# One place a weight unit for the small pieces of attention and retention, in place of two

**Profile.** How to read it: one execution, slowest core, us unless ns; L and a number is a source line. 1 busy time by engine, 2 the same in 40 slices (tenths; PEclk the granted TensorE clock), 3 DMA queues, 4 the chain that set the end, 5 groups by cost and what they waited for, 6 DMA issues and landing times.

```text
span 982.1 us, 18692 instructions
## 1 busy us (share of the span) xinstructions
PE 973.3 (99%) x7286; PEld 954.0 (97%) x7286; DVE 633.1 (64%) x1246; ACT 396.7 (40%) x695; POOL 85.7 (9%) x140
## 2 busy tenths in 40 slices
PE   8999999999999999999999999999999999999998
PEld 7999999999999999999999999999999999999997
DVE  5545676757665633435458899535996469966772
ACT  4424533434243522223455555424543235434352
POOL 2123212112100000010003000000000000030000
PEclk9999999999999999999999999999999999999999
DMA  8434221222222232246604533521334223365221
GB/s 215 129 113 132 83 70 55 65 76 64 62 69 66 75 90 83 76 127 185 182 4 119 201 86 87 152 65 50 108 96 133 66 56 106 93 212 181 86 55 44
DMA packets 166214, 98.68 MB, mean 100 GB/s; under 512 B 14657, under 2 KB 162529, under 8 KB 165873
## 3 DMA queue, kind: packets, MB, share of 16 engines
q1 hardware_dynamic: 159904, 79.19, 28.5%
q0 software_dynamic: 4336, 16.67, 4.8%
q10 hardware_dynamic: 1888, 1.64, 0.6%
HBM read 86.79 MB, written 10.75 MB: 99 GB/s over the span
## 4 chain that ended last, share of the span: by engine, by line
PE 97%; DVE 1%; DMA 1%; SPq 1%; issue 0%; ACT 0%; DVEq 0%
PE acc L683 37%; PE acc L960 11%; PE acc L961 11%; PE acc L962 11%; PE small L960 6%; PE small L961 6%; PE small L962 6%; PE small L829 1%; PE small L875 1%; PE small L846 1%; PE small L879 1%; PE small L838 1%; DMA x_row<-in_x_sample 1%; PE small L877 1%; PE acc L791 1%; PE small L1117 1%
## 5 line engine op out<-in xcount | busy, mean ns | idle before, releaser
L683 PE MATMUL acc<-xh,whi 128*128 128x288 f32 x720 | 158.7, 301 | 0.0
L683 PE MATMUL acc<-xl,whi 128*128 128x288 f32 x720 | 153.4, 294 | 0.0
L683 PE MATMUL acc<-xh,wlo 128*128 128x288 f32 x720 | 153.4, 294 | 0.0
L1143 ACT ACTIVATE whi<-raw 128x1024 fp32r<-128x1024 f32 (+1 forms) x61 | 61.1, 1002 | 199.5 <-PE acc L683 196.4
L683 PEld LDWEIGHTS acc<-xh,whi 128*128 128x128 f32 x720 | 114.0, 188 | 5.5 <-issue 4.7
L683 PEld LDWEIGHTS acc<-xh,wlo 128*128 128x128 f32 x720 | 115.0, 188 | 0.0
L683 PEld LDWEIGHTS acc<-xl,whi 128*128 128x128 f32 x720 | 114.9, 188 | 0.0
L1961 DVE TENSOR_TENSOR wlo<-raw,whi 128x512 fp32r<-128x512 f32 (+2 forms) x93 | 81.0, 872 | 50.0 <-ACT whi L1357 34.2
L960 PE MATMUL acc<-yh,whi 128*128 128x288 f32 x360 | 107.0, 297 | 0.0
L962 PE MATMUL acc<-yh,wlo 128*128 128x288 f32 x360 | 106.1, 295 | 0.0
L1634 DVE TENSOR_TENSOR wlo<-raw,whi 128x1024 fp32r<-128x1024 f32 (+1 forms) x63 | 73.0, 1159 | 44.3 <-ACT whi L1143 43.4
(11 more groups left out here) (326 smaller groups left out, 2396.5 us busy)
## 6 DMA issues: line engine op xcount, KB each, us to landing
raw<-in_w_in SPq DMA_DIRECT2D x92, 256.0 KB, 3.2
raw<-in_w_ffn_gate SPq DMA_DIRECT2D x44, 256.0 KB, 3.5
raw<-in_w_ffn_up SPq DMA_DIRECT2D x44, 256.0 KB, 4.2
raw<-in_w_ffn_down SPq DMA_DIRECT2D x32, 256.0 KB, 3.7
res<-x_scratch POOLq DMA_DIRECT2D x16, 288.0 KB, 4.6
raw<-in_w_branch_ret SPq DMA_DIRECT2D x16, 256.0 KB, 3.0
raw<-in_w_out SPq DMA_DIRECT2D x16, 256.0 KB, 4.4
raw<-in_w_ffn_down SPq DMA_DIRECT2D x16, 192.0 KB, 4.0
```

What stands on the lines that cost most here:

```text
L683: ins = nc.tensor.matmul(acc[:, a, hf, 0:HALF], w[:, s, at:at + P], x(k)[:, hf * HALF:(hf + 1) * HALF], start=first and n == 0 and m == 0, ...
L1143: nc.scalar.activation(whi[:, s, 0:n], raw[:, s, 0:n], ACT.Copy).then_inc(hi_ready, 1)
```

**Starting point.**

- median of three runs: 983.88 us
- profiled execution: 983.8 us, span 982.1 us
- TensorE matmul busy: 973.3 us (99%)
- TensorE weight load busy: 954.0 us (97%)
- VectorE busy: 633.1 us (64%)
- ScalarE busy: 396.7 us (40%)
- GpSimd busy: 85.7 us (9%)
- chain that ended last: TensorE 97%, L683 alone 37%

**Computes.**

```python
z = h @ w_in                      # q/k/v of attention, q/k/v and gate of retention, two branch gates
# attention, 8 heads, per block of rows
s = q @ k.T * 64 ** -0.5          # masked to the window
m = max(max(s), sink); p = exp(s - m)
w = p / (sum(p) + exp(sink - m))
o_a = w @ v
# retention, 4 heads, chunkwise, carried state
intra = ((q @ k.T) * decay) @ v
cross = (q @ state) * exp(log_g * (n + 1))
state = exp(log_g * L) * state + (k * k_dec).T @ v
o_r = groupnorm(intra + cross) * silu(g_r)
merged = sigmoid(gate_a) * (o_a @ w_branch_attn) + sigmoid(gate_r) * (o_r @ w_branch_ret)
...                               # output projection, norms, SwiGLU, layer input embedding
```

**Patch.** On TensorE the pieces of place 2t-1 no longer stand behind unit t-1: they stand in the middle of unit t, directly ahead of those of place 2t. Place 11 stays behind the sixth unit. In place 7 the division of attention's second pass goes ahead of retention's C piece. On VectorE the odd places' pieces follow the split of the next weights and, in the heads, the rotation; one exception for the split of t == 1 goes. ScalarE's and GpSimd's code stays as it is, but for the order within place 7.

```diff
--- before.py
+++ after.py
@@ -123,7 +123,7 @@
     [("ret", "B", 1), ("ret", "A", 2), ("ret", "N", 1), ("att", "C", 0)],
     [("ret", "C", 1), ("att", "A", 1)],
     [("ret", "B", 2), ("ret", "A", 3), ("ret", "N", 2)],
-    [("ret", "C", 2), ("att", "N", 1)],
+    [("att", "N", 1), ("ret", "C", 2)],
     [("att", "B", 1), ("ret", "B", 3), ("ret", "A", 4), ("ret", "N", 3)],
     [("ret", "C", 3), ("att", "C", 1)],
     [("ret", "B", 4), ("ret", "N", 4), ("v", None, 0)],
@@ -909,10 +909,14 @@
 
             def six_jobs(u, j, per, i, h, b, r, slot):
 
+                def inside(t):
+                    if t > 0:
+                        pieces(2 * t - 1, h, b, r, slot)
+                    pieces(2 * t, h, b, r, slot)
+
                 for t in range(6):
-                    run_unit(unit(u + t, per, i), unit(j + t, per, i), (xh, xl),
-                             between=lambda: pieces(2 * t, h, b, r, slot))
-                    pieces(2 * t + 1, h, b, r, slot)
+                    run_unit(unit(u + t, per, i), unit(j + t, per, i), (xh, xl), between=lambda: inside(t))
+                pieces(11, h, b, r, slot)
 
             pe.wait_ge(ckt_ready, 1)
             pe.wait_ge(kv_rows, 1)
@@ -1849,14 +1853,11 @@
             def head(h, b, r, slot, rslot):
                 for t in range(6):
                     pieces(2 * t, h, b, r, slot, rslot)
-                    if t == 1:
-                        split_lo(unit(U_HEAD + 2, 6, h))
                     job_out(t, h)
-                    pieces(2 * t + 1, h, b, r, slot, rslot)
-                    if t > 0:
-                        split_lo(unit(U_HEAD + t + 2, 6, h))
+                    split_lo(unit(U_HEAD + t + 2, 6, h))
                     if t in (0, 2):
                         rotate(t, h, slot)
+                    pieces(2 * t + 1, h, b, r, slot, rslot)
 
             head(0, 0, None, 0, None)
             for h in range(1, RH):
@@ -1878,9 +1879,9 @@
                     dve.wait_ge(g_ready, 2 * RH)
                 wait(dve, gate_sig[a], t // 2)
                 scaled_out(zt[:, a, :], w, a, U_GATE + t)
+                split_lo(unit(U_GATE + t + 2) if t < 6 else unit(U_MRG + t - 6), n=(GROUP if t == 6 else KD) * P)
                 if t < 6:
                     pieces(2 * t + 1, None, RH, RH - 1, None, (RH - 1) % 2)
-                split_lo(unit(U_GATE + t + 2) if t < 6 else unit(U_MRG + t - 6), n=(GROUP if t == 6 else KD) * P)
                 if t >= 5:
                     branch_parts(range(BRANCH_TILES[t - 5], BRANCH_TILES[t - 4]))
             def gated(u, j, per, c, n, slot, col):
```

**Predicted.** TensorE was taken to bound the stretch. To 983.9 us the prediction added 3.5 for waits at the second attention pass and took off 0.5 for fewer changes: 986.9 us, range 983.8 to 990.5.

**Outcome.** The edit cost 0.57% of the run time.

The change made the kernel slower: 989.4 us (median of six runs, 988.87 to 990.76) against 983.92 us before (median of six runs), ratio 1.0057 with a 95% interval of 1.0047 to 1.0067. The profiled execution took 989.17 us, span 987.5, which is 5.4 us more than before. TensorE's busy time hardly moved (973.8 us against 973.3); what came is mainly idle time in front of three kinds of its small pieces.

The account below looks back on a forecast made before the run.

Parts of the forecast that it names:

- The main cause: Second attention pass: VectorE's split, now ahead of the division, makes TensorE wait; 3.5 us over all five sections.
- 4.2 us from the unit's end to the divided probabilities: VectorE, second pass: 0.1 to high part's start, 1.06 for it, 1.22 split, 1.54 division, some 0.25 signals.
- 3.4 us to TensorE's arrival: TensorE reaches the second pass's transposes after half a unit and the output transposes, 3.17 + 0.22 us.
- the 0.4 forecast: Last section: smaller pieces, so TensorE's wait for the division was estimated at 0.4 us.
- the 0.25 us allowed: Signals in the chain from the unit's end to the divided probabilities, some 0.25 us of its 4.2.
- the step that failed: First section: smaller pieces, so TensorE's wait at the second pass was estimated at 0.7 us, against 0.8 in full sections.
- a forecast saving of 0.5: TensorE: joining places takes away five changes between units and pieces per section, 0.1 us a section, 0.5 in all.
- The joined places elsewhere: Joined places other than the second attention pass's: 1.3 us of other pieces between producer and consumer hides the copies.
- the surcharge behind a score piece: TensorE: the half unit behind a score piece takes 0.21 us more; this will mostly move to whichever piece comes next.
- The order within the joined place: Place 7: dividing ahead of the gated output keeps TensorE's wait from being 0.4 us longer.
- The strongest way to the other side: Not slower by over 0.3%: VectorE's rows overlap, wait 0.2 us a section, fewer changes give 1 us back: 983.9 us.

Follow-up runs that it names:

- both put back: The changed kernel with the first section in the order of before and, in the other four, the division ahead of the split: 983.1 us, ratio 0.9996.

**Why the prediction was right in its direction and range, and short in its size.**

The forecast was 986.9 us with a range of 983.8 to 990.5; the measured time is 989.4 us. The range held it; the loss was 5.5 us where 3.0 were forecast. The loss lies in five stretches of six weight units each, called sections here: the first has attention pieces only, the next three are full (attention and retention), the last has 64 rows. Joined places means that TensorE's small pieces stand once a unit, in its middle, in place of twice. Attention's pieces come in two passes a section.

**The main cause was named.** The main cause is VectorE's new order: the split of the next weights (L1638, 1.22 us), which waits for ScalarE's high part, stands ahead of the division of the second attention pass, and TensorE stands idle at the transposes of those probabilities, 1.23 us in the first section, 0.54 in each full one and 0.38 in the last, 3.2 us in all. With the division alone put ahead of the split the kernel took 985.17 us, 1.7 above the kernel before beside it, and that idle time was 0.0. So this order is worth about 4 of the 5.5 us, and the later score piece of the second attention pass is harmless. The other 1.6 us come from the joined places of the first section. Neither half of the change is good alone: VectorE's new order with TensorE's places as before took 991.28 us, TensorE's joined places with VectorE's old order (but the division still ahead of the gated output) 992.43 us, each with waits that the whole change does not have.

**The full sections: right in sum, partly by luck.** The prediction had 4.2 us from the unit's end to the divided probabilities, 3.4 us to TensorE's arrival, so 0.8 us. Measured: the unit ended at 195.82 us and the transposes began at 199.74, 3.9 us, with 0.54 idle. The transposes then took 1.09 us in place of 0.87 behind the wait, so that the whole was 0.76, and the sections lost 0.69 to 0.73. The last section lost 0.46 against the 0.4 forecast. Signals and overlap between VectorE's instructions took less than the 0.25 us allowed; the slower first piece behind a wait was not in the sum. The two errors happen to cancel.

**The first section: the step that failed.** It was put at 0.7 us and lost 3.04. These 2.3 us are nearly the whole gap of 2.5 between forecast and result; beside them a forecast saving of 0.5 did not come, and the full sections lost 0.3 less than forecast. Two statements were wrong for it.
- "The joined places elsewhere hold 1.3 us of other pieces between producer and consumer, which hides the copies." The first section has no retention pieces. There the transposes, VectorE's 0.69 us copy and the product with v follow each other bare (0.88 us idle), and later the product, ScalarE's 0.39 us copy and the transposes of v (0.66 us idle). With only the division put right, that section still lost 1.60 us, and these two waits were the only idle time left.
- The second pass's wait was estimated at 0.7 us, a little under that of the full sections, where the unit's end starts the chain. Here the exponentials did: VectorE's order put the mask behind split and rotation, at 85.68 us, the exponentials ended at 89.03, about 0.9 us after the unit's end, and behind them came the high part (from 88.93), the split (90.01) and the division (91.15 to 92.43). That made 1.23 us of wait, and 0.22 for the slower transposes behind it. The split ahead of the mask took 2.21 us in place of 1.22; by an estimate from these rows, the high part could otherwise have started right behind the unit, about 0.7 us earlier, and the wait would have been about 0.5 us, as in the full sections. With VectorE's order alone changed, and TensorE's places as before, the section lost 1.46 us, by the same wait of 1.23 us; 1.60 and 1.46 make the 3.04 within 0.02.

With the first section alone put back, the kernel took 985.8 us, and that section 43.30 us as before. With both put back it took 983.1 us against 983.5, ratio 0.9996 with an interval of 0.9986 to 1.0005: within that interval nothing of the loss is left.

**What joining places saves: less than forecast.** 0.5 us was estimated; with both put back, four sections still have joined places, and the sections came to 0.10 us less than before, which the timing does not show. The forecast's own remark, that the surcharge behind a score piece moves to whatever follows, held in full: the half unit behind the joined place took 3.18 us where the one behind the score piece had taken 3.38, and the retention product, now behind the score piece, went from 0.43 to 0.63 us.

**The order within the joined place: right in kind, too small by more than a factor of three.** The prediction gave dividing ahead of the gated output 0.4 us a section, the length of the gated output. But the gated output waits for TensorE's output transposes, which come only at the end of the half unit; whatever stands behind it on VectorE starts after that. With the gated output first the wait was 1.97 us against 0.54, 1.4 longer, and in three of the four sections with retention a fall of the granted clock added 1.7 us more: 999.4 us for the kernel.

**The strongest way to the other side**, a wait of 0.2 us a section with 1 us given back by fewer changes, failed at both ends: the wait was 0.54 us and more, and nothing came back.

The Trainium skill says of this engine, in "DVE: scalar operands, raw-bit mode, write accounting and state across instructions", section 5, that VectorE's queue is one in-order queue. The trace agrees: the exponentials of the second pass had ended at 195.78 us, and the division began at 198.14, when the split begun at 197.00 was ending.

**What to carry to other kernels.**

An engine that is 64% busy and "not the bottleneck" still sets the time through the order of its queue: before moving a piece, add up, from the last event that it waits for, everything in front of it on its own engine, and compare with the arrival of the consumer. An instruction that waits late (here a split behind another engine's high part, or a copy of what TensorE has yet to make) should stand behind work whose inputs are there. Joining two places is safe only where independent work stands between a piece and the reader of its result, so do the sum for the section that lacks that work. And where the rows show no gap at a change between kinds of matmul, expect little from fewer changes: here it was 0.10 us.

**What the runs showed of the hardware that was not expected.**

**A wait of 1.97 us can halve TensorE's clock behind it, and need not.** With the gated output first, the same wait stood in three full sections, after at least 7 us of full activity at a granted clock of 1.00. Behind it the clock was 0.50 (1.2 GHz) for some microseconds in two of them and stayed 1.00 in one. The last section had 1.82 us and the fall as well. In the second section the transposes behind the wait took 1.88 us in place of 1.09, and the section 1.7 us more than the one without the fall. The waits of the changed kernel in its sections, 1.23 us at most, left the clock at 1.00. The Trainium skill, "TensorE: Matmul & The Clock Gate", part 1, names two states of the clock gate, 1.2 and 2.4 GHz; the granted clocks of 0.50 and 1.00 agree. A value between is read here as a window that holds both: behind the wait of the second section it is 0.70 from 148 to 150 us, and in half microseconds 0.50 up to 149.0, then 0.80, then 1.00 from 149.5.

**The same at the start of a run.** The run with VectorE's order alone changed has the same first 60 us of program as the kernel before, yet it came to its first score matmul 2.5 us later. The windows of TensorE, of that run:

```profile
8.00:12.00 4.00, 2.17 (x15) 0.90 1.14 314
12.00:16.00 4.00, 4.00 (x17) 0.50 1.20 263
16.00:20.00 4.00, 4.00 (x23) 0.75 0.71 156
```

The kernel before had 1.00 in all three, with 2.73 us busy in the first. Ahead of the fall TensorE had been idle for 1.83 us for input rows, in the kernel before for 1.26 us. But the length of this wait does not settle it. The profiled run with the division alone ahead of the split waited 1.34 us there and fell as well, in its second of these windows:

```profile
12.00:16.00 4.00, 4.00 (x19) 0.58 1.21 256
```

The run with the gated output first waited 1.31 us and stayed at 1.00. What decides whether the clock falls, here or in the sections, stays open. The program is the same there in all these kernels, so part of the distance between single runs comes from this, and a section's own length says more than the end time.

**VectorE's split took 2.21 us in place of 1.22** in the first section (82.09 us), where the change laid it beside GpSimd's multiply of the rotation (81.78 to 83.21 us, 1.43 us). Before, the split started at 82.68 us, behind that multiply's end (82.54), and took 1.22 us. Other splits of the changed kernel go the same way: the one at 187.55 us took 2.20 us with such a multiply from 187.24 to 188.68, and the one at 170.35 took 1.57 with one that ended at 170.84. In the full sections this cost TensorE nothing, as those splits also stand in the run with both repairs; only in the first section did the chain run through it. The Trainium skill, "GPSIMD Engine Reference", Specifications, says that VectorE instructions with two inputs in SBUF contend with GpSimd for the interfaces; these rows agree, though no run here took the multiply away.
